# Expert products with a stationary operand of 128 columns in place of 96

### Which function is being tuned?

```python
def moe_swiglu(h, w_router, w_gate, w_up, w_down):
    t = h.reshape(B * S, Dm)                                   # 256 x 1024
    probs = jax.nn.softmax((t @ w_router).astype(jnp.float32), axis=-1)
    top_p, top_i = lax.top_k(probs, TOP_K)                     # 2 of 8 experts
    top_p = top_p / jnp.sum(top_p, axis=-1, keepdims=True)
    combine = jnp.sum(jax.nn.one_hot(top_i, N_EXPERTS) * top_p[..., None], axis=1)
    for e in range(N_EXPERTS):                                 # w_gate[e], w_up[e]: 1024 x 3584
        out = out + combine[:, e:e + 1] * swiglu(t, w_gate[e], w_up[e], w_down[e])
```

### What was edited?

The buffers xeT and actT get 128 columns for each feature block in place of 96. ScalarE and VectorE write the first 96 columns as before; the last 32 are never written by the expert stage. The gate, up and down products read all 128 columns and write all 128 partitions of their bank; the evacuations read the first 96 partitions as before.

```diff
-        xeT = take(2, KT, CAP)
-        actT = take(2, 4, CAP)
+        xeT = take(2, KT, P)
+        actT = take(2, 4, P)
...
-                            last = product(bank(int(kind == "up"))[0:CAP, :], lambda w: xeT[:, w, 4 * half + k, :],
+                            last = product(bank(int(kind == "up")), lambda w: xeT[:, w, 4 * half + k, :],
                                            lambda w: part(n, w, 4)[:, k, :], half == 0 and k == 0, half == 1 and k == 3)
...
-                                last = product(bank(2 + d)[0:CAP, :], lambda w: actT[:, w, 2 * half + k, :],
+                                last = product(bank(2 + d), lambda w: actT[:, w, 2 * half + k, :],
                                                lambda w: part(n, w, 2)[:, k, d * 512:(d + 1) * 512],
...
-                    nc.scalar.copy(xeT[:, 0, 4 * q:4 * q + 4, :],
+                    nc.scalar.copy(xeT[:, 0, 4 * q:4 * q + 4, 0:CAP],
                                    bank(5 + q)[:, 0:4 * CAP].rearrange("p (a b) -> p a b", a=4)).then_inc(xe_hi, 1)
...
-                nc.scalar.copy(actT[:, 0, :, :], bank(4)[:, 0:4 * CAP].rearrange("p (a b) -> p a b", a=4)).then_inc(actT_hi, 1)
+                nc.scalar.copy(actT[:, 0, :, 0:CAP], bank(4)[:, 0:4 * CAP].rearrange("p (a b) -> p a b", a=4)).then_inc(actT_hi, 1)
...
```

More of the change, by code:

```diff
@@ L1401, in tokens_lo @@
                     dve.wait_ge(xe_hi, i * 2 + (q + 1))
-                    v.tensor_tensor(xeT[:, 1, 4 * q:4 * q + 4, :], bank(5 + q)[:, 0:4 * CAP].rearrange("p (a b) -> p a b", a=4),
-                                    xeT[:, 0, 4 * q:4 * q + 4, :].bitcast(F32), ALU.subtract).then_inc(xe_ready, 1)
+                    v.tensor_tensor(xeT[:, 1, 4 * q:4 * q + 4, 0:CAP], bank(5 + q)[:, 0:4 * CAP].rearrange("p (a b) -> p a b", a=4),
+                                    xeT[:, 0, 4 * q:4 * q + 4, 0:CAP].bitcast(F32), ALU.subtract).then_inc(xe_ready, 1)
             def actT_rest(c, i):
                 dve.wait_ge(actT_hi, i * CHUNKS + (c + 1))
-                v.tensor_tensor(actT[:, 1, :, :], bank(4)[:, 0:4 * CAP].rearrange("p (a b) -> p a b", a=4),
-                                actT[:, 0, :, :].bitcast(F32), ALU.subtract).then_inc(actT_ready, 1)
+                v.tensor_tensor(actT[:, 1, :, 0:CAP], bank(4)[:, 0:4 * CAP].rearrange("p (a b) -> p a b", a=4),
+                                actT[:, 0, :, 0:CAP].bitcast(F32), ALU.subtract).then_inc(actT_ready, 1)
             tokens_lo(0)
```

### What did one profiled run look like?

One profiled execution on the slowest core, in us unless ns is written; L12 is line 12 of the kernel. 1 busy time (PEld: TensorE's weight loads), 2 busy tenths in 40 slices (PEclk: granted clock), 3 DMA queues, 4 the chain that ended last, 5 costly groups with the idle time before them and its releaser, 6 DMA issues.

```text
span 1764.9 us, 25254 instructions
## 1 busy us (share of the span) xinstructions
PE 1690.5 (96%) x9586; PEld 1338.5 (76%) x9586; DVE 1348.9 (76%) x1210; ACT 1004.0 (57%) x810; POOL 82.2 (5%) x29
## 2 busy tenths in 40 slices
PE   6997999989999999799999999999999999999997
PEld 6986999978888988677677677677677677676775
DVE  5775555577778595588788798888888888888887
ACT  4563433343333433377677677677676677676776
POOL 0000000013223040000000000000000000000000
PEclk9998999999999999899999999999999999999999
DMA  8452655645334251599999999999999999999993
GB/s 275 140 182 72 191 190 185 194 134 191 103 111 130 84 184 58 214 346 367 328 342 376 328 343 368 327 352 367 329 344 373 326 348 376 318 350 356 342 346 144
DMA packets 234356, 460.34 MB, mean 261 GB/s; under 512 B 7120, under 2 KB 83152, under 8 KB 234192
## 3 DMA queue, kind: packets, MB, share of 16 engines
q1 hardware_dynamic: 234320, 459.85, 74.0%
HBM read 458.77 MB, written 1.05 MB: 261 GB/s over the span
## 4 chain that ended last, share of the span: by engine, by line
PE 59%; issue 34%; POOL 4%; DVE 1%; ACT 1%; DVEq 0%; POOLq 0%; ACTq 0%
PE ps L530 18%; PE ps L531 18%; PE ps L532 18%; POOL arena L1466 4%; PE ps L783 2%; PE ps L797 1%; PE ps L844 1%; ACT split L872 1%; PE ps L706 0%; PE ps L732 0%; DVE arena L1442 0%; PE ps L766 0%; PE ps L720 0%; DVE split L1084 0%; PE ps L580 0%
## 5 line engine op out<-in xcount | busy, mean ns | idle before, releaser
L1084 DVE TENSOR_TENSOR split<-raw,split 128x2048 fp32r<-128x2048 f32 x376 | 869.4, 2314 | 221.4 <-ACT split L872 217.0
L872 ACT CAST split<-raw 128x2048 fp32r<-128x2048 f32 x376 | 717.9, 1910 | 376.9 <-PE ps L532 375.0
L530 PE MATMUL ps<-split,frarena 128*96 128x512 f32 (+2 forms) x1624 | 625.6, 385 | 5.1 <-DVE arena L1262 3.8
L531 PE MATMUL ps<-split,frarena 128*96 128x512 f32 (+2 forms) x1624 | 618.8, 381 | 0.0
L532 PE MATMUL ps<-split,frarena 128*96 128x512 f32 (+2 forms) x1624 | 614.9, 379 | 0.0
L530 PEld LDWEIGHTS ps<-split,frarena 128*96 128x96 f32 (+1 forms) x1624 | 269.8, 166 | 103.5 <-issue 8.5
L532 PEld LDWEIGHTS ps<-split,frarena 128*96 128x96 f32 (+1 forms) x1624 | 269.6, 166 | 98.5
L531 PEld LDWEIGHTS ps<-split,frarena 128*96 128x96 f32 (+1 forms) x1624 | 269.5, 166 | 92.0 <-issue 1.9
L530 PE MATMUL ps<-hT,split 128*128 128x256 f32 x672 | 191.2, 285 | 15.7 <-DVE arena L1262 8.4
L531 PE MATMUL ps<-hT,split 128*128 128x256 f32 x672 | 188.9, 281 | 0.0
L532 PE MATMUL ps<-hT,split 128*128 128x256 f32 x672 | 188.7, 281 | 0.0
(11 more groups left out here) (186 smaller groups left out, 1395.7 us busy)
## 6 DMA issues: line engine op xcount, KB each, us to landing
raw<-in_moe_w_gate SPq DMA_DIRECT2D x98, 1024.0 KB, 5.3
raw<-in_moe_w_up SPq DMA_DIRECT2D x97, 1024.0 KB, 5.7
raw<-in_moe_w_down SPq DMA_DIRECT2D x88, 1024.0 KB, 5.2
raw<-in_w_kv SPq DMA_DIRECT2D x24, 1024.0 KB, 7.7
raw<-in_hgrn_w_in SPq DMA_DIRECT2D x16, 1024.0 KB, 6.9
cst<-in_moe_w_up SPq DMA_DIRECT2D x16, 1024.0 KB, 6.3
cst<-in_moe_w_down SPq DMA_DIRECT2D x16, 1024.0 KB, 5.5
raw<-in_dil_w_q SPq DMA_DIRECT2D x12, 1024.0 KB, 6.5
```

Source lines behind the costliest of these rows:

```text
L530: mm(out, stationary(0), moving(0), start=start, stop=False, **more)
L531: mm(out, stationary(0), moving(1), start=False, stop=False, **more)
L872: nc.scalar.copy(split[:, SPLIT_OF[n], 0, :], raw_of(n)).then_inc(hi_ready, 1)
L1084: v.tensor_tensor(split[:, s, 1, :], raw_of(n), split[:, s, 0, :].bitcast(F32), ALU.subtract).then_inc(split_ready, 1)
```

### How long did it take before?

| | |
|---|---|
| median of 3 runs | 1761.82 us (1761.72 to 1768.94) |
| span of the profiled execution | 1764.9 us; of the three times only 1768.94 is longer than it |
| TensorE matmuls (PE) | 1690.5 us busy, 96% of the span |
| TensorE weight loads (PEld) | 1338.5 us busy, 76% |
| VectorE (DVE) / ScalarE (ACT) | 1348.9 us, 76% / 1004.0 us, 57% |
| mean granted TensorE clock | 0.986 |
| transfers from memory | 458.77 MB read, 261 GB/s over the span |

### What did the forecast say?

The prediction took TensorE's matmul stream in the expert stage as the limit: 1761.8 us, less 9.5 for shorter steps, plus 1.0 for exposed longer loads, about 1753; forecast 1753.2 us, range 1750.5 to 1762.5.

### What happened to the run time?

The kernel needs nearly the same time, 0.37% less.

The kernel with the change takes 1756.81 us (median of 14 runs, 1753.88 to 1761.7), the one before 1762.94 us (14 runs, 1761.28 to 1768.94). The ratio is 0.9963, with a 95% interval of 0.9955 to 0.9971: faster by 0.37%, about 6.5 us (0.0037 x 1762.94).

A forecast was written before the change was run, and what follows sets the result against it.

The forecast's parts named there:

- the pace of the stream: Expert stage: TensorE's matmul stream is the limit, with no idle time to speak of at clock 1.00.
- the weight loads off it: Expert stage: loads of 162 ns (96 columns) or 187 to 188 ns (128) stay hidden under roughly 230 ns steps.
- about 755 us: Where the prediction let the expert stage begin; it runs from there to the end.
- the gap: Projection step 228.9 ns against expert step 231.25 ns, taken as shape or row pitch; 9.5 us less in all.
- The rival named in the prediction: Expert stage: 2.35 ns belong to the stage, not the width; nothing won, about 1764 us; no separate chance given.
- the 2.35 ns: Expert products: time predicted to be saved on each of 4032 products, 9.5 us in all.
- the longer loads 1 us: After short transposes, scatter and gather: some 72 unhidden loads, each up to 26 ns, 0 to 1.9 us, estimated 1 us.
- 4032: Expert stage: 3 x 1344 products, each predicted to take 2.35 ns less.
- The outcome, faster but by less than half a per cent: Whole kernel: change within half a per cent, chance 0.48, beside faster 0.45 and slower 0.07.

### Why was the prediction in part right?

**The main cause.** The expert stage is a stream of matmuls that TensorE never leaves, and the change shortened the step from one matmul to the next from 231.45 to 229.12 ns; the stage became 6.9 us shorter, net of longer exposed loads. Neither the 128 columns nor the new pitch does that: with the pitch alone the step was 233.3 ns and the kernel took 1.0036 of the time before, with the width alone 232.3 ns and 1.0043. It is the two together, in the place that the token buffers happen to have relative to the weight rows. With the token buffers of the changed kernel moved by 128 bytes and no other instruction altered, the step was 233.3 ns and the ratio 1.0059; with the weight rows moved by the same 128 bytes as well, 229.12 ns and 0.9952; with the weight rows moved by 128 bytes and all that lies behind them by 512, 233.3 ns and 1.0091. The 21 runs of the two kernels at 229.12 ns took 1753.65 to 1761.7 us, the 8 runs of the two at 233.3 ns 1771.55 to 1783.0 us. The second of these slower kernels is slower in the expert stage and in the stages ahead of it, whose stationary operand was moved against the weight rows too.

**Right: what bounds the stage and what is hidden.** The prediction put the pace of the stream on the critical path and the weight loads off it. The loads grew from 162 to 188 ns each, by 103.2 us in all, and the kernel became faster. The granted clock over the expert products was 1.00 before and after. The prediction let the stage begin at about 755 us; the first gather started at 733.83 and the first expert product at 741.04 us, but no term of its sum used this. The Trainium skill, "TensorE: Matmul & The Clock Gate", section "LDWEIGHTS (loading the stationary operand)", has the time of a load grow with its columns, at 1.2 columns per ns; by that, 32 more are an estimated 26.7 ns, and the trace's 26 ns agree.

**Right as a number, wrong as a reason: the pace.** The prediction read 228.9 ns from the attention's output projection, also 128 columns against 512, set it against 231.25 ns in the experts, and took the gap for one of shape or of pitch. The expert step did become 229.1 ns. But the width alone and the pitch alone each missed it, and the projection itself went to 233.4 ns when the weight rows were moved by 128 bytes against its stationary operand. The projection's 228.9 ns were the pace of its layout as well as of its shape. The changed kernel gives the experts that layout too: in the order of allocation the token buffers begin 24,576 bytes, 48 x 512, behind the projection's stationary operand hT, and the blocks of both lie at multiples of 512 bytes from there. The prediction named the pitch but did not check where the buffers begin, and there it had luck: with an offset of 32 columns, 128 bytes, the experts ran at 233.3 ns beside a projection at 228.9 ns in the same execution, and the gain of 0.37% was a loss of 0.59%. The rival named in the prediction, that the 2.35 ns belong to the stage, does not hold either, since the step changed within the stage.

The Trainium skill, "TensorE: Matmul & The Clock Gate", section "Step-by-step: what each phase is for", says that the load of the next weights takes no read bandwidth from the running matmul. The runs measure no read bandwidth and so neither bear this out nor refute it. What they show is that with equal loads and equal matmuls the step was 229.1 or 233.3 ns, by where the stationary block lay relative to the moving rows. Whether the two reads hinder each other, or what else does it, stays open.

**Mis-sized: the exposed loads and the sum.** The prediction gave the longer loads 1 us where nothing hides them. Measured, the first step behind the transposes and the gather grew from about 288 to 316 ns at 56 places, 56 x 28 = 1.6 us, and with the first steps behind the other interruptions it is 1.7 us. The interruptions themselves, with the steps into and out of them, took 0.4 us more, for which the prediction had no term. An item has 504 expert matmuls in nine uninterrupted groups; without the first step of each group 486 steps run at the pace of the stream, 3888 in eight items, where the prediction counted 4032. In the traces they take 899.8 us before and 890.9 after, 8.9 us less. That makes 8.9 - 1.7 - 0.4 = 6.8 us, against 6.9 us measured for the stage and about 6.5 us by the ratio; the prediction had 8.5. The stream would have given 0.6 us more, had not the first group of 36 matmuls run at 233.3 ns in four of the eight items (4 x 34 x 4.2 ns).

**The forecast as a whole.** 1753.2 us was forecast from a median of 1761.8, and 1756.81 measured beside a median of 1762.94. Of the distance of 3.6 us, 1.1 us are the median of before, which more runs moved. The terms above make 1.7 us: 0.6 the stream, 0.7 the longer loads, 0.4 the interruptions. The last 0.8 us lie between the stage in two profiles (6.9 us) and the medians of all runs (6.1 us), and nothing here divides them further. The outcome, faster but by less than half a per cent, was the one given the largest chance, 0.48.

### What carries over to other kernels?

A step read from another stage is worth something only for the same layout: check that the two operands lie alike before a difference of one or two per cent is put down to their shape. Where a stream of matmuls with a new stationary operand each time is the limit, it pays to try a few offsets of the stationary buffer against the moving one; here 128 bytes decided about 1% of the kernel's time (ratios 0.9963 and 1.0059). And a gain of that kind is bound to the layout: 128 bytes allocated between the two operands took it away.

### What was not expected of the hardware?

The stream of matmuls has several paces for the same number of moving columns, at a granted clock of 1.00 and with no wait in it: 226.7, 229.1, 230.3, 231.4, 232.3 and 233.3 ns for 512 moving columns. Which one it takes depends on the distance between the two operands' places (128 bytes: 229.1 against 233.3 ns) and on the columns of the stationary operand (at one pitch and place 96 columns: 233.3, 112: 230.3, 128: 229.1). In some layouts two paces occur with neither of these changed, and what selects one is not shown: with 80 columns read, 226.7 and 231.2 ns in groups that follow one another; in the changed kernel 229 and 233.3 ns in the groups of 36; and in the dense layer 113.3 or 117.7 ns for 256 moving columns in executions of unchanged instructions. That last difference is 3.8 us between the two profiles, over half of what the change itself brought.
